# Opening row norms ahead of the weight sums, every second opening row scaled on ScalarE, and the down weights' loads over eighteen units

**Trace summary.** One profiled execution on the slowest core, in us unless ns is written; L12 is line 12 of the kernel. 1 busy time (PEld: TensorE's weight loads), 2 busy tenths in 40 slices (PEclk: granted clock), 3 DMA queues, 4 the chain that ended last, 5 costly groups with the idle time before them and its releaser, 6 DMA issues.

```text
span 2764.0 us, 51699 instructions; the slowest of 8 cores (2739.9 to 2764.0 us)
## 1 busy us (share of the span) xinstructions
PE 2610.6 (94%) x16520; PEld 1285.6 (47%) x16520; DVE 1556.0 (56%) x2427; ACT 1368.8 (50%) x1934; POOL 1142.4 (41%) x1017
## 2 busy tenths in 40 slices
PE   5899999999999999998889988889899999999998
PEld 2344444444444444445555555554344444444444
DVE  6574774674673587874322211256665765775762
ACT  3350550451450355545788999984433532542541
POOL 5671671681570353442111000125744743761750
PEclk9999999999999999997999999989999999999999
DMA  5963553563448334336432110325844544544522
GB/s 164 227 201 133 176 206 130 170 212 129 165 148 194 120 115 145 116 98 161 124 98 68 63 63 32 112 88 179 238 148 168 184 153 153 183 153 147 189 100 99
DMA packets 114231, 397.52 MB, mean 144 GB/s; under 512 B 12848, under 2 KB 48304, under 8 KB 90928
## 3 DMA queue, kind: packets, MB, share of 16 engines
q1 hardware_dynamic: 106064, 377.35, 40.4%
q0 software_dynamic: 7904, 16.86, 3.7%
HBM read 343.00 MB, written 68.03 MB: 149 GB/s over the span
## 4 chain that ended last, share of the span: by engine, by line
PE 71%; ACT 7%; issue 6%; DVE 5%; POOL 5%; DMA 5%; DVEq 0%; ACTq 0%; POOLq 0%; SPq 0%
PE A_X L33 11%; PE C_X L33 11%; PE A_Y L317 7%; PE C_Y L317 7%; PE D_pS L33 6%; ACT D_PT L1392 6%; PE A_X L317 5%; PE A_Z L317 5%; PE C_Z L317 5%; PE C_X L317 5%; PE B_pP L33 3%; PE D_pY L33 2%; DMA C_stg<-f2w 2%; PE D_pO L33 2%; DMA A_stg<-f1w 2%
## 5 line engine op out<-in xcount | busy, mean ns | idle before, releaser
L1392 ACT ACTIVATE D_PT<-D_pS 128x1024 bf16<-128x1024 f32 x576 | 517.6, 950 | 96.6 <-PE D_pS L33 84.9
L33 PE MATMUL A_X<-A_W2h,A_aT 128*128 128x512 bf16 x1408 | 309.9, 379 | 0.1
L251 POOL TENSOR_TENSOR A_ring<-A_stg 128x1024 bf16<-128x1024 f32 x88 | 208.3, 2367 | 217.5 <-PE A_Y L317 116.0
L317 PE MATMUL C_Y<-C_S,C_ring 128*128 128x512 bf16 x1056 | 260.6, 381 | 18.2 <-DVE C_X L534 18.2
L1268 POOL TENSOR_TENSOR D_rr<-D_ss,G_mhalf 128x4 f32<-128x4 f32 x64 | 65.1, 1018 | 512.0 <-DVE D_ss L1415 512.0
L317 PE MATMUL A_Y<-A_S,A_ring 128*128 128x512 bf16 x1056 | 260.3, 382 | 15.4 <-DVE A_X L534 15.3
L33 PEld LDWEIGHTS D_pO<-D_V,D_PT 128*128 128x128 bf16 x4224 | 207.7, 99 | 115.5 <-issue 12.0
L251 POOL TENSOR_TENSOR C_ring<-C_stg 128x1024 bf16<-128x1024 f32 x88 | 208.3, 2367 | 109.5 <-PE C_Y L317 56.0
L33 PE MATMUL D_pO<-D_V,D_PT 128*128 128x65 bf16 x4224 | 229.2, 196 | 0.5 <-ACT D_PT L1392 0.5
L33 PEld LDWEIGHTS A_X<-A_W2h,A_aT 128*128 128x128 bf16 x1408 | 136.4, 98 | 159.7 <-issue 1.2
L33 PE MATMUL D_pS<-D_qc,D_Kb 70*128 70x512 bf16 (+3 forms) x672 | 193.3, 360 | 16.4 <-ACT D_PT L1392 12.9
(11 more groups left out here) (174 smaller groups left out, 4553.0 us busy)
## 6 DMA issues: line engine op xcount, KB each, us to landing
A_stg<-f1w SPq DMA_DIRECT2D x88, 1024.0 KB, 4.9
C_stg<-f2w SPq DMA_DIRECT2D x88, 1024.0 KB, 5.6
A_xres<-x SPq DMA_DIRECT2D x32, 512.0 KB, 3.3
x1s<-A_xres SPq DMA_DIRECT2D x32, 512.0 KB, 2.8
B_xin<-x1s SPq DMA_DIRECT2D x32, 512.0 KB, 6.0
D_xres<-x1s SPq DMA_DIRECT2D x32, 512.0 KB, 4.2
x2s<-D_xres SPq DMA_DIRECT2D x32, 512.0 KB, 2.9
C_xin<-x2s SPq DMA_DIRECT2D x32, 512.0 KB, 5.0
```

What stands on the lines that cost most here:

```text
L33: return e.matmul(out, lhsT=lhsT, rhs=rhs, start=first, stop=last)
L251: e.tensor_tensor(out=rg[:, 3:5, :, :], in0=st[:, 1, :, :].rearrange("p (m k) f -> p m k f", m=2), in1=st[:, :, 0:4, :], op=ALU.subtract). ...
L317: ins = e.matmul(out[n % 2][:, :], lhsT=rg[:, block, k, :], rhs=moving[:, k, :], start=first and k == 0, stop=k == 3, skip_group_check=True)
L1392: e.activation(out=self.PT[n % 3][:, 0:width], in_=self.pS[n % 2][:, 0:width], func=AF.Exp).then_inc(self.s_P, 1)
```

**Old kernel.**

| what | value |
|---|---|
| median of 3 runs | 2764.39 us (2762.66 to 2767.21) |
| the profiled execution | 2765.5 us; spans of its cores 2739.9 to 2764.0 us |
| TensorE busy, slowest core (core 4) | 2610.6 us, 94% |
| VectorE, ScalarE, GpSimd busy | 56%, 50%, 41% |
| core 4, 120 to 140 us (first block of A) | TensorE busy 10.41 us, granted clock 0.90, DMA share 0.99 |
| core 4, 160 to 180 us (same block, down weights issued) | TensorE busy 20.00 us, granted clock 1.00, DMA share 0.56 |
| core 4, 1960 to 1980 us (first block of C) | TensorE busy 14.03 us, granted clock 0.83, DMA share 0.96 |

**Task.**

```python
D_MODEL, BATCH, SEQ, D_FF = 1024, 8, 4096, 2816

def rmsnorm(x, g):
    return x * lax.rsqrt(jnp.mean(x * x, axis=-1, keepdims=True) + EPS) * g

def swiglu(h, w1, w3, w2):
    return (jax.nn.silu(h @ w1) * (h @ w3)) @ w2

def reference(x, ...):
    x = x + 0.5 * swiglu(rmsnorm(x, ffn1_norm_g[0]), ffn1_w1[0], ffn1_w3[0], ffn1_w2[0])
    x = x + hybrid_mixer(rmsnorm(x, mix_norm_g[0]), ...)   # spatial gating heads and forgetting attention
    x = x + 0.5 * swiglu(rmsnorm(x, ffn2_norm_g[0]), ffn2_w1[0], ffn2_w3[0], ffn2_w2[0])
    return rmsnorm(x, final_norm_g)
```

**Change tried.** In the opening of stage A, ScalarE and GpSimd do the norms of all eight row tiles ahead of the weight copies and sums of unit 0; six row tiles, not four, are loaded ahead of the first weights. Of the eight scalings of rows, VectorE keeps the even ones and ScalarE does the odd ones, with a new function `act_hbf`. In the first block of both SwiGLU stages the 12 pieces of down weights are issued in the units 1, 2, 4, 5, 7, 8, ..., 16, 17 and not in 2 to 13.

```diff
--- before.py
+++ after.py
@@ -280,8 +280,8 @@
             b, nxt = 8 * (i - self.i0), not self.last_block(i)
             for f in range(NFF):
                 self.pool_prep(e, NFF * i + f + 2)
-                if b == 0 and 2 <= f < 14:
-                    self.pool_w2(e, f - 2)
+                if b == 0 and 1 <= f < 19 and f % 3:
+                    self.pool_w2(e, 2 * (f // 3) + f % 3 - 1)
                 if f in (14, 16) and nxt:
                     self.pool_norm(e, b + 8 + (f - 14) // 2)
             if nxt:
@@ -415,6 +415,16 @@
             e.wait_ge(self.s_sq2, 8 * ((rl - 8) // 8) + max(0, rl % 8 - 3))
         e.activation(out=self.junk[:, :], in_=buf[:, :], func=AF.Square, accum_out=self.ssq[:, rl:rl + 1]).then_inc(self.F.sq, 1)
 
+    def act_hbf(self, e, rl):
+
+        r = self.g0 + rl
+        e.wait_ge(self.F.rstd, r + 1)
+        e.wait_ge(self.F.hbf, r)
+        if r >= 2:
+            e.wait_ge(self.F.tp, r - 1)
+        e.activation(out=self.hbf[r % 2][:, :], in_=self.xbuf(rl)[0][:, :], func=AF.Copy,
+                     scale=self.rstd[:, rl:rl + 1]).then_inc(self.F.hbf, 1)
+
     def act_fin(self, e, gl, before):
         e.wait_ge(self.F.xadd, 2 * (self.g0 + gl) + 2)
         e.wait_ge(self.F.sq, self.g0 + before)
@@ -463,6 +473,8 @@
     def dve_norm(self, e, rl):
         r = self.g0 + rl
         e.wait_ge(self.F.rstd, r + 1)
+        if r > 0:
+            e.wait_ge(self.F.hbf, r)
         if r >= 2:
             e.wait_ge(self.F.tp, r - 1)
         e.tensor_scalar(out=self.hbf[r % 2][:, :], in0=self.xbuf(rl)[0][:, :], scalar1=self.rstd[:, rl:rl + 1],
@@ -1505,10 +1517,10 @@
 
     def sp_prog(e):
         e.dma_start(out=K.gfm[0][:, :], in_=dr["f1g"]).then_inc(K.s_gfm[0], 16)
-        for rl in range(4):
+        for rl in range(6):
             A.sp_load_x(e, rl)
         A.sp_load_w(e, 0)
-        for rl in range(4, 8):
+        for rl in range(6, 8):
             A.sp_load_x(e, rl)
         A.sp_load_w(e, 1)
         A.sp_load_w(e, 2)
@@ -1523,11 +1535,9 @@
         e.memset(K.mhalf[:, :], -0.5).then_inc(K.s_mh, 1)
         e.dma_start(out=K.ident[:, :], in_=dr["ident"]).then_inc(K.s_ident, 16)
         e.wait_ge(K.s_mh, 1)
-        for rl in range(4):
+        for rl in range(8):
             A.pool_norm(e, rl)
         A.pool_prep(e, 0)
-        for rl in range(4, 8):
-            A.pool_norm(e, rl)
         A.pool_prep(e, 1)
         e.dma_start(out=K.tri[:, :], in_=dr["nmask"]).then_inc(K.s_tri, 16)
         e.memset(K.lsc[:, 0:64], 1.0).then_inc(K.s_lsc, 1)
@@ -1548,11 +1558,12 @@
         C.pe_body(e, lambda q: None)
 
     def act_prog(e):
-        for rl in range(4):
+        for rl in range(8):
             A.act_norm(e, rl)
+            if rl % 2 == 0 and rl > 0:
+                A.act_hbf(e, rl - 1)
         A.act_prep(e, 0)
-        for rl in range(4, 8):
-            A.act_norm(e, rl)
+        A.act_hbf(e, 7)
         A.act_prep(e, 1)
         A.act_body(e)
         for g in range(4):
@@ -1565,7 +1576,7 @@
         e.wait_ge(K.s_gfm[0], 16)
         A.dve_norm(e, 0)
         for r in range(8):
-            if r < 7:
+            if r % 2 and r < 7:
                 A.dve_norm(e, r + 1)
             A.dve_evac(e, r)
         A.dve_body(e, lambda q: B.dve_first(e, q))
```

**Estimate beforehand.** The prediction took the kernel to be bound by TensorE, waiting in the opening and each SwiGLU stage's first block. It summed 11 + 8 (waits) + 2 (clock) + 6 (opening) = 27 us off 2764, so 2738 us, range 2726 to 2752.

**After the run.** About level: a run takes 0.36% less time than it did.

The kernel became faster by a little over a third of what was forecast: ratio to before 0.9964, 95% interval 0.9954 to 0.9974, about 10 us of 2764 (the medians of the seven runs of each kernel are 2754.78 and 2766.99 us). Some executions have the cores of one die or of both at a lower granted clock and take longer, so the ratios leave them out, and of the profile of the spread alone, where cores 0 to 3 were so, only cores 4 to 7 are read.

What follows compares the result with a forecast made beforehand.

Steps and rivals of the forecast that it cites:

- weights which land late make TensorE's waits in the first blocks: First blocks of A and C: late loads make TensorE wait 15.3 us (A) and 10.1 us (C) on core 4.
- the waits go away because the loads fit: First blocks, units 1 to 18: 105 us of loads just fit in 109 us, giving 11 + 8 us back.
- the row loads bunched at units 10 to 12 leave something: First blocks: row loads bunched at units 10 to 12 leave waits, 4 us in A and 2 us in C.
- the clock gives back 2 us: First blocks: the clock, 0.83 to 0.91 around the waits, gives 2 us more back.
- the opening gains 6 us: Opening of stage A: four scalings leave VectorE and half the sums move ahead; TensorE's first product comes 6 us earlier.
- later sums still collide with GpSimd's weight sums: Opening: the later sums still collide with GpSimd's weight work; unit 0's weights are ready only at about 29 us.
- The sum: Whole kernel: 11 + 8 + 2 + 6 = 27 us, all on TensorE's path, so 2738 us.

**Why the prediction was wrong.**

The main cause of the small gain: what bound the first block of the two SwiGLU stages, A and C, was the way round two staging buffers (a load lands, GpSimd makes its sums, the buffer's next load is issued), and spreading the down weights doesn't shorten it enough. With a third staging buffer in A, and the down weights in the same units, TensorE's waits in A's first block went from 10.8 us to 0.3 us and the ratio from 0.9964 to 0.9926; in C, left with two buffers, 8.7 us of waits stayed.

- **That weights which land late make TensorE's waits in the first blocks** was right, and so was that the down weights' traffic delays them: with nearly three quarters of the down weights left out the waits fell from 10.8 to 2.2 us in A and from 6.4 to 0.5 us in C.
- **That the waits go away because the loads fit** is the step that failed: the prediction added up 105 us of DMA for 109 us of units and left only 4 us of waits in A and 2 us in C, 11 and 8 us back. The loads did fit: with the third buffer TensorE ran without a gap on six of the eight cores, at a DMA share of 0.87 to 0.93. But throughput over the block was not the limit. A unit's load is issued only when GpSimd is done with the buffer two units earlier, so of 12.1 us some 4.9 us go to sums and about 7 us are left for landing. With down weights on the way a landing took 6 to 11 us (cores 0 and 6), beside the row loads 12 to 15 us. Measured, mean of the cores: waits 14.0 to 10.8 us in A and 7.4 to 6.4 in C with the whole change, 3.2 and 1.0 us back. With the spread put in alone no time came back that can be read (ratio 0.9984, 0.9955 to 1.0013; on cores 4 to 7 14.9 us of waits in A before and after): the longest wait of a core fell from over 10 to 3.4 to 5.1 us, and there were more of them, 29 in place of 17. With the same bytes cut into one even piece per unit 10.3 us stayed in A: landings of 7.7 us in the median are still above 7. A late landing then reached TensorE by ScalarE's order, which puts the copy of the weights of unit n+2 ahead of the Silu of unit n; with the copy behind the Silu 10.1 us of waits stayed in A, under another name.
- **That the row loads bunched at units 10 to 12 leave something** was right in kind: they were priced into 4 us, and moving the residual rows out of the bunch took 4.4 us off A's waits.
- **That the clock gives back 2 us** hung on the waits going. The granted clock of A's first block (50 to 170 us) rose a little, from 0.94 to 0.97 before to 0.97 to 0.99 with the change, but the two blocks became 2.5 + 1.7 us shorter, just what the waits gave (3.2 + 1.0 us): nothing is left over for the clock. With the third buffer it was 1.00 on all cores, and there A's block became 13.9 us shorter for 10.5 us of waits.
- **That the opening gains 6 us** was mis-sized. The first product did start about 7 us earlier (42.4 to 35.5 us in the mean of the cores), but the next product waited for sums of rows and started at 40.6 us in place of 44.2, a gain of 3.6 us. The prediction had said that later sums still collide with GpSimd's weight sums, but it took the first product as the mark and not the first that needs the sums. The change freed the sums of the first two pairs of rows from GpSimd and laid those of the last two pairs beside it. The four operations of a pair take 1.8 us alone; before, the pairs took 4.8, 4.0, 5.2 and 1.8 us, after 1.8, 1.8, 7.2 and 5.9 us on core 0: the stretching was moved, not removed, 15.8 us against 16.7. So the gain on VectorE's path can only come from the four scalings that left it, 4.8 us as they stood.
- **The sum**: 27 us were forecast, 10 us measured (0.9964, 0.9954 to 0.9974); 3.6 us for the opening and 2.5 + 1.7 us for the blocks make 7.8 us, inside that interval. That the blocks gave their part is not shown by the times: the new opening without the spread measured 0.9966 (0.9943 to 0.9989), as much as the whole change.

The Trainium skill, "DMA: Bandwidth & Descriptors", section "Issuing engines are not separate DMA queues", says that loads issued by different engines run on the same 16 DMA engines and interleave. The traces agree: with nearly three quarters of GpSimd's down weights left out, the unit weights, which SyncE issues, landed in a median of 5.3 us in place of 7.8 on core 4, and 6.4 in place of 7.3 on core 6 (50 to 170 us).

**What to carry to other kernels.**

Before spreading loads, draw the round of one buffer: landing, the work that frees it, the next issue, against the time of as many units as there are buffers. If the round is longer than that, evening out the traffic moves the wait about and one more buffer can remove it, as here in A, though each load then lands later (10.4 us and not 7.8 in the median on core 4). DMA engines that are busy for only 0.76 to 0.82 of a stretch in which the consumer waits, as here, are a reason to look at the round before calling it bandwidth. Look at short windows too: beside the row loads on core 4 the engines were full for 20 us with two buffers (0.99) and with three (1.00), and only with two did TensorE wait there. And take as the mark of an opening the first product that needs the last input, not the first product.

**What was not expected of the hardware.**

- With the rows loaded later, cores 1, 3, 4 and 6 waited 3.3 to 5.2 us in A and cores 0, 2, 5 and 7 waited 8.1 to 9.5 us, and the first kind opened earlier (39.5 to 40.1 us against 40.4 to 41.3 us). The same four cores opened earlier with the whole change (39.5 to 40.3 us against 41.0 to 41.3). What makes one core of each pair (0 and 1, 2 and 3, ...) the later one was not tried.
- The stage between, from A's last down product to C's first product, took 965.9 us in the profile before and 961.0 us after (means of the cores), though nothing in it was changed; with the opening alone it took 963.8 us. A difference of 5 us of one profile to another in an untouched stage is possible, and none of it is counted here.
